# A two-block network on one core: the low parts of the second mixer's gate, value and key weights move from VectorE to GpSimd

**Profiler page.** How to read it: one execution, slowest core, us unless ns; L and a number is a source line. 1 busy time by engine, 2 the same in 40 slices (tenths; PEclk the granted TensorE clock), 3 DMA queues, 4 the chain that set the end, 5 groups by cost and what they waited for, 6 DMA issues and landing times.

```text
span 1363.9 us, 18289 instructions
## 1 busy us (share of the span) xinstructions
PE 1307.9 (96%) x7056; PEld 900.1 (66%) x7056; DVE 667.5 (49%) x1154; ACT 468.6 (34%) x722; POOL 76.4 (6%) x81
## 2 busy tenths in 40 slices
PE   6999999999999999999999999989999998999997
PEld 6988887955655444454444454448966686799986
DVE  5575678632435323222223222237876777765552
ACT  5455574311122211111111111125333675654442
POOL 5640200100000000000000000000000000000000
PEclk9999999999999999999999999999999999999999
DMA  9553748939654699999999999994414433555540
GB/s 353 208 185 132 246 139 289 358 105 350 226 210 185 256 429 429 428 429 428 429 429 429 428 429 429 428 403 169 155 62 148 176 124 124 185 185 186 186 154 31
DMA packets 102254, 363.88 MB, mean 267 GB/s; under 512 B 4034, under 2 KB 29893, under 8 KB 89840
## 3 DMA queue, kind: packets, MB, share of 16 engines
q1 hardware_dynamic: 98880, 353.91, 66.8%
q0 software_dynamic: 3120, 9.05, 2.1%
q10 hardware_dynamic: 192, 0.06, 0.0%
HBM read 361.96 MB, written 1.05 MB: 266 GB/s over the span
## 4 chain that ended last, share of the span: by engine, by line
PE 65%; DMA 22%; DVE 7%; ACT 2%; issue 2%; SPq 0%; ACTq 0%; DVEq 0%
PE bank L494 33%; DMA ring<-in_w 22%; PE bank L880 8%; PE bank L1217 4%; PE bank L564 4%; PE bank L573 2%; DVE ring_parts L1265 2%; PE bank L898 2%; PE bank L808 1%; PE bank L1029 1%; PE bank L856 1%; PE bank L555 1%; PE bank L595 1%; DMA ring<-in_w_xkv 1%; ACT ring_parts L2045 1%
## 5 line engine op out<-in xcount | busy, mean ns | idle before, releaser
L2045 ACT ACTIVATE ring_parts<-ring 128x1024 fp32r<-128x1024 f32 x210 | 218.0, 1057 | 224.1 <-PE bank L494 198.7
L1265 DVE TENSOR_TENSOR ring_parts<-ring,ring_parts 128x1024 fp32r<-128x1024 f32 x190 | 228.4, 1224 | 121.6 <-ACT ring_parts L2045 118.4
L880 PE MATMUL bank<-ring,arena 128*64 128x512 f32 x512 | 226.1, 594 | 12.5 <-DMA ring<-in_w 11.8
L494 PE MATMUL bank<-ring_parts,arena_parts 128*128 128x512 f32 x896 | 230.5, 393 | 6.2 <-DVE ring_parts L1265 4.1
L881 PE MATMUL bank<-ring,arena 128*64 128x512 f32 x512 | 226.5, 595 | 0.0
L494 PEld LDWEIGHTS bank<-ring_parts,arena_parts 128*128 128x128 f32 x896 | 167.2, 189 | 44.4 <-DVE ring_parts L1265 6.8
L494 PE MATMUL bank<-arena_parts,ring_parts 128*128 128x256 f32 x1376 | 178.3, 287 | 2.7 <-DVE arena_parts L1271 2.4
L494 PEld LDWEIGHTS bank<-arena_parts,ring_parts 128*128 128x128 f32 x1376 | 174.0, 196 | 3.2 <-DVE arena_parts L1271 2.8
L880 PEld LDWEIGHTS bank<-ring,arena 128*64 128x64 f32 x512 | 67.6, 137 | 153.6 <-issue 153.6
L494 PE MATMUL bank<-ring_parts 128*128 128x512 f32 (+1 forms) x624 | 117.2, 346 | 3.3 <-DVE ring_parts L1265 2.1
L898 PE MATMUL bank<-ring,arena 128*64 128x512 f32 x512 | 113.4, 595 | 1.1 <-DMA ring<-in_w 1.1
(11 more groups left out here) (376 smaller groups left out, 1393.8 us busy)
## 6 DMA issues: line engine op xcount, KB each, us to landing
ring<-in_w SPq DMA_DIRECT2D x96, 2048.0 KB, 16.9
ring<-in_w_in SPq DMA_DIRECT2D x27, 2048.0 KB, 9.1
ring<-in_w_ada SPq DMA_DIRECT2D x12, 2048.0 KB, 8.4
ring<-in_w_ffn_gate SPq DMA_DIRECT2D x11, 1024.0 KB, 5.4
ring<-in_w_ffn_up SPq DMA_DIRECT2D x11, 1024.0 KB, 7.9
ring<-in_w_ffn_down SPq DMA_DIRECT2D x5, 2048.0 KB, 8.3
ring<-in_w_xkv SPq DMA_DIRECT2D x4, 2048.0 KB, 16.3
ring<-in_w_out SPq DMA_DIRECT2D x4, 2048.0 KB, 14.4
```

The lines of the kernel that those rows point to most:

```text
L494: mm = pe.matmul(ps[:, o:o + width], *pair, start=(o == 0 and kk == 0 and ha + hw == 0), stop=(kk == kn - 1 and (ha, hw) == terms[-1] and ...
L880: pe.matmul(PS[2][0:C, :], xgT[:, k, j, :], w1u[:, k, :], start=(k == 0), stop=(k == KD - 1))
L1265: dve.tensor_tensor(low, src, high, ALU.subtract).then_inc(low_ready, 1)
L2045: act.activation(high, src, ACT.Copy).then_inc(high_ready, 1)
```

**Starting point.**

| | us |
|---|---|
| median of 3 executions | 1368.06 |
| lowest and highest | 1365.46, 1374.89 |
| the profiled execution, its own time | 1365.64 |
| its span in the profile | 1363.9 |
| PE busy | 1307.9 (96%) |
| PE weight loads busy | 900.1 (66%) |
| DVE busy | 667.5 (49%) |
| ACT busy | 468.6 (34%) |
| POOL busy | 76.4 (6%) |

**Task.**

```python
h = modulate(rmsnorm_2(x, g_mix_pre[layer]), sh1, sc1)
proj = h @ w_in[layer]                       # 1024 x 5120: hyena 1536, q, k, v 512 each, gates 2048
y_hy = hyena_branch(proj[..., :OFF_Q], *hy_p) @ w_hy_up[layer]
q = rope_2d(proj[..., OFF_Q:OFF_K]..., row, col)
k = rope_2d(proj[..., OFF_K:OFF_V]..., row, col)
v = proj[..., OFF_V:OFF_G]...
...
o = diff_attention(q, k_all, v_all, lam)
y_att = heads_out(o, subln_g, lam_init) @ w_att_up[layer]
g_hy, g_att = jnp.split(jax.nn.sigmoid(proj[..., OFF_G:]), 2, axis=-1)
mixed = (g_hy * y_hy + g_att * y_att) @ w_out[layer]
```

**Modification.** The list of units whose low parts GpSimd forms is now by name: in1 to in5 as before, and p3, p5, p6, p7, p8, p9. GpSimd takes the 24 new quarters one after the other, after its last table write and ahead of the load of one row table; TensorE waits for them on GpSimd's counter; VectorE skips them, and its calls of `split_low` between the filter and attention steps are gone. The number of quarters and the high parts on ScalarE stay as they are.

```diff
--- before.py
+++ after.py
@@ -319,7 +319,10 @@
 
 
         bank_full = [sem(f"bank_full{b}") for b in range(8)]
-        POOL_LOWS = range(4, 24)
+        POOL_UNITS = [f"in{j}" for j in range(1, 6)] + ["p3", "p5", "p6", "p7", "p8", "p9"]
+
+        def pool_quarters(n):
+            return sum(entry[0] in POOL_UNITS for entry in SPLIT[:n])
         part_read = sem("part_read")
         high_ready, low_ready = sem("high_ready"), sem("low_ready")
         act_high, act_low = sem("act_high"), sem("act_low")
@@ -461,10 +464,11 @@
 
             def quarter_low(name, q):
                 n = quarter_at(name, q)
-                if n in POOL_LOWS:
-                    pe.wait_ge(s["pool_low"], n - POOL_LOWS[0] + 1)
+                on_pool = pool_quarters(n + 1)
+                if name in POOL_UNITS:
+                    pe.wait_ge(s["pool_low"], on_pool)
                 else:
-                    pe.wait_ge(low_ready, n + 1 if n < POOL_LOWS[0] else n + 1 - len(POOL_LOWS))
+                    pe.wait_ge(low_ready, n + 1 - on_pool)
 
             def quarter_ready(name, q):
                 quarter_high(name, q)
@@ -1256,9 +1260,9 @@
 
                 for _ in range(count):
                     n = lows[0]
-                    lows[0] += 1
-                    if lows[0] == POOL_LOWS[0]:
-                        lows[0] += len(POOL_LOWS)
+                    while n < len(SPLIT) and SPLIT[n][0] in POOL_UNITS:
+                        n += 1
+                    lows[0] = n + 1
                     if n < len(SPLIT):
                         src, low, high = quarter(n)
                         dve.wait_ge(high_ready, n + 1)
@@ -1819,14 +1823,12 @@
             split_low()
             convolve3(4)
             convolve3(5)
-            split_low(2)
             for t in range(NT):
                 ps = full(dve, f"utok{t}0")
                 did(dve.tensor_copy(UT[:, t, 0:512], ps[:]), free(f"utok{t}0"))
             emptied(dve, "p4_0", "p4_1")
             dve.wait_ge(s["rope_in"], 32)
             rotate(Kall)
-            split_low(2)
             dve.wait_ge(s["rowsh_in"], 16)
 
             def filtered(o):
@@ -1852,20 +1854,15 @@
                     did(dve.tensor_tensor(Z[:, t, :], Ytmp[:, t, :], UT[:, t, (o + 1) * 512:(o + 2) * 512], ALU.mult), s["Z_ready"])
 
             filtered(0)
-            split_low(1)
             gated_on(0)
-            split_low(3)
             emptied(dve, "p3_0", "p3_1")
             rotate(Q)
             filtered(1)
-            split_low(2)
             gated_on(1)
-            split_low(1)
 
             def tile_places(k):
                 return [(slice(None), slice(0, 4), slice(t * P, (t + 1) * P)) for t in range(NT)]
             split_banks(["zT0", "zT1"], zT_parts, tile_places(4))
-            split_low(2)
 
             def columns(n):
                 o = 8 + 8 * (n % 2)
@@ -1896,15 +1893,13 @@
             for n in range(H * NT):
                 if n + 1 < H * NT:
                     maxima(n + 1)
-                split_low(1)
                 if n + 1 < H * NT:
                     differ(n + 1)
                 if n:
                     attended(n - 1)
-            split_low(1)
             attended(H * NT - 1)
             did(dve.tensor_scalar(Oc, O, 2.0 ** 80, -2.0 ** 80, ALU.min, ALU.max), s["O_clamped"])
-            split_low(3)
+            split_low(1)
             dve.wait_ge(s["O_rms"], 1)
             did(dve.tensor_scalar(stat[:, 40:48], stat[:, 32:40], 2.0 ** 128 * OSCALE ** 2, OSCALE, ALU.is_lt, ALU.mult))
             did(dve.tensor_scalar(stat[:, 32:40], stat[:, 32:40], 1.0 / DV, EPS * OSCALE ** 2, ALU.mult, ALU.add), s["O_ms"])
@@ -2512,10 +2507,13 @@
                     src = src[0].rearrange("(r p) -> r p", p=P)
                 pool.dma_start(sheet[o:o + n, :], src).then_inc(s["sheet2_in"], 16)
 
-            for n in POOL_LOWS:
-                src, low, high = quarter(n)
-                pool.wait_ge(high_ready, n + 1)
-                pool.tensor_tensor(low, src, high, ALU.subtract).then_inc(s["pool_low"], 1)
+            def pool_lows(names):
+                for n, entry in enumerate(SPLIT):
+                    if entry[0] in names:
+                        src, low, high = quarter(n)
+                        pool.wait_ge(high_ready, n + 1)
+                        pool.tensor_tensor(low, src, high, ALU.subtract).then_inc(s["pool_low"], 1)
+            pool_lows(POOL_UNITS[0:5])
 
             for h in range(H):
                 full(pool, f"mrow{h}")
@@ -2564,6 +2562,7 @@
             emptied(pool, *jobs_of("xout", 2, 2))
             did(pool.iota(rt[:, 704:736], [[1, NE]], base=0, channel_multiplier=0, allow_small_or_imprecise_dtypes=True), s["order_ready"])
 
+            pool_lows(POOL_UNITS[5:])
             pool.wait_ge(s["Z_ready"], 4)
             pool.dma_start(rows[:, 3, :], w["g_ffn_post_2"].broadcast_to([P, D])).then_inc(s["rowsh_in"], 16)
```

**Forecast.** TensorE was taken to set the pace between 985 and 1125 us; closing idle gaps of 1.07 + 1.16 = 2.2 us takes 1368.06 to 1365.8 us, with a range of 1361 to 1371.

**After the run.** Run time went up by 1.1%.

The changed kernel took 1383.53 us (median of 4, 1381.18 to 1386.74) where the kernel before took 1368.05 us (median of 4): ratio 1.0113, 95% interval 1.0074 to 1.0152. That is 15 us slower, where 2 us faster was forecast. The profiled execution took 1381.18 us with a span of 1379.5 us, 15.6 us more than before.

What follows compares the result with a forecast made beforehand.

Steps and rivals of the forecast that it cites:

- so I expect no slower VectorE: Whole kernel: VectorE's low parts averaged 1224 ns with GpSimd's 20 beside some, so VectorE's slowing was put at nothing.
- The gain of 1.07 us ahead of the second inverse transform: Filter stage: without three low parts (3.50 us) before q's rotation and the second filter product, TensorE's 1.07 us idle closes.
- The gain of 1.16 us in the attention loop: Attention loop, 1064.08 us: a VectorE low part behind a maximum holds TensorE's filler by 1.16 us; GpSimd has it done before.
- The gap that the prediction held fixed at 0.91 us: Middle of the attention loop: TensorE's gap of 0.91 us is ScalarE's eviction and stays.
- The step that GpSimd keeps up with TensorE: Changed stretch: GpSimd needs 2.44 us per quarter, TensorE at least about 2.75 and 5.4 in the attention loop.
- The rival that the prediction named: High parts come just in time; 24 quarters each show 1.21 us, 29 us, about 1395 us; slower by over 1%: 0.04.

**Why the prediction was wrong.**

The main cause: GpSimd's subtraction reads SBUF, and VectorE instructions with two SBUF inputs wait for it until it ends, up to 2.4 us each. In the filter stage these stalls delayed VectorE's filter products and TensorE waited for them, 6.02 and 4.49 us where it had waited 1.07, and then ran at half clock for a while (2.3 and 1.7 us more). With the 24 new subtractions replaced by pairs of memsets, which read nothing, the kernel took 1367.4 us beside 1366.6 for the kernel before, so all but about 1 us of the 15 comes of GpSimd's reading. With only the 12 subtractions of the filter stage on GpSimd it took 1379.6 us, with only the 12 of the attention loop 1371.0.

- **The step that failed: "so I expect no slower VectorE".** The prediction put the slowing of VectorE at nothing, and in its place VectorE needed 22 us more for the work that it kept; four rope products alone took 9.48 us for 0.90. The prediction took VectorE's mean of 1224 ns per low part over the whole kernel as evidence, because GpSimd's first 20 subtractions lay in the same kernel. None of those VectorE low parts ran beside one of GpSimd's: between 20.65 and 87.72 us VectorE had no low part, and GpSimd's ran from 21.82 to 85.1. A mean over instances that never overlap says nothing of overlap. The trace of before had the answer in another place. VectorE's timeline there, operations of 4 partitions by 256 on SBUF data:

```profile
...
66.96 2.59 DVE L1369 TENSOR_TENSOR rows<-rows 4x256 f32<-4x256 f32 x1
69.58 2.77 DVE L1370 TENSOR_TENSOR_SCAN rows<-rows 4x256 f32<-4x256 f32 x1
72.39 2.30 DVE L1371 TENSOR_SCALAR rows<-rows 4x256 f32<-4x256 f32 x1
74.73 2.50 DVE L1372 TENSOR_TENSOR rows<-rows 4x256 f32<-4x256 f32 x1
```

and GpSimd's, in the same kernel:

```profile
...
66.87 14.99 POOL L2518 TENSOR_TENSOR ring_parts<-ring,ring_parts 128x1024 fp32r<-128x1024 f32 x6 [2.77 <-ACT ring_parts L2045]
...
```

  The same size took 0.28 us (a tensor_scalar at 61.05 us, while GpSimd was idle), 0.41 us (a tensor_tensor at 65.80) and 0.68 us (a scan at 66.25, before GpSimd's next subtraction); it takes 2.3 to 2.8 us as long as GpSimd subtracts without a pause. The tensor_scalar is held too, though it has one SBUF input. The sharpest form of the evidence is the size: 4x256 or 128x128 elements take what one GpSimd instruction takes. The Trainium skill states the rule, in "SBUF — State Buffer", section "Who interferes with whom": a VectorE instruction with two SBUF inputs contends with a GpSimd instruction that reads SBUF, not with one that only writes it, through a shared read interface that is held for the whole instruction. This case's runs agree on all three points: 2.43 us for a rope product beside a subtraction, 0.28 us beside a memset, 0.74 us on average beside subtractions of a quarter of the size.

- **The gain of 1.07 us ahead of the second inverse transform missed by its sign.** VectorE did start the rotation of q 3.4 us earlier after the gating, but the stalls up to the filter product were 2.0, 2.2, 1.4 and 1.3 us, 6.9 in all, and the wait grew by the difference, to 4.49. With memsets in place of the subtractions it closed, as forecast: the mechanism of that term was right where VectorE isn't blocked. The first inverse transform, which waited for nothing before, wasn't in the sum at all: four stalled rope products (8.6 us more) and two stalled steps of the filter product (2.6 us more) lay ahead of it. Against these 11.2 us stood a slack of 1.2 us, 2.4 us of low parts that were gone, and 1.5 us for which VectorE had waited for TensorE's forward transform; that leaves about the 6.0 us that TensorE waited.

- **The gain of 1.16 us in the attention loop was taken back some 17 us later.** The filler that a late low part had held started at once. But the loop there is paced by a chain of VectorE and ScalarE: maxima, exponentials, difference. In the kernel before, VectorE's low part lay inside its wait for the exponentials:

```profile
...
1063.88 0.17 DVE L1879 TENSOR_SCALAR stat<-stat 128x2 f32<-128x2 f32 x1
1064.08 1.23 DVE L1265 TENSOR_TENSOR ring_parts<-ring,ring_parts 128x1024 fp32r<-128x1024 f32 x1
1065.79 0.17 DVE L1884 RECIPROCAL stat<-stat 128x2 f32<-128x2 f32 x1 [0.48 <-ACT actT L2369]
...
```

  With memsets and no low part on VectorE, the same place is a plain wait:

```profile
...
1061.61 0.17 DVE L1876 TENSOR_SCALAR stat<-stat 128x2 f32<-128x2 f32 x1
1063.59 0.17 DVE L1881 RECIPROCAL stat<-stat 128x2 f32<-128x2 f32 x1 [1.81 <-ACT actT L2364]
...
```

  From the end of the scaling (TENSOR_SCALAR) to the reciprocal it is 1.74 us with the low part and 1.81 us without. Taking the low part out speeds up nothing in the loop; TensorE runs ahead and waits later, 2.27 us for the eviction of the gates where it had waited 1.16 and 0.91. The gap that the prediction held fixed at 0.91 us was thus not independent of the gap that it removed. In the changed kernel the small scaling of the maxima (L1876, one SBUF input) was held too, until GpSimd's subtraction ended. VectorE's and GpSimd's timelines, then L1876 with min/median/max in ns, where it took 169 to 171 before:

```profile
...
1080.90 0.97 DVE L1876 TENSOR_SCALAR stat<-stat 128x2 f32<-128x2 f32 x1
...
```

```profile
...
1079.48 2.36 POOL L2515 TENSOR_TENSOR ring_parts<-ring,ring_parts 128x1024 fp32r<-128x1024 f32 x1 [10.47 <-ACT ring_parts L2040]
...
```

```profile
...
L1876 DVE TENSOR_SCALAR stat<-stat x8: 169/380/968, 1071.8 to 1110.6; 128x2 f32<-128x2 f32 x8
...
```

  Over four steps of the loop (start to start of the maxima) that made 21.04 us for 19.12, and the late wait 3.49 us; with memsets the four steps took 19.78 us and the wait was 2.27. With only the attention part's 12 quarters moved the kernel lost 4.8 us.

- **The step that GpSimd keeps up with TensorE held.** Its subtractions took 2.45 us on average, and TensorE waited for none. The rival that the prediction named, late low parts with 1395 us, didn't happen; the loss came by an engine that the change had relieved.

- **TensorE's clock was left out of the sum.** Behind the wait of 6.02 us the granted clock was 0.50, that is 1.2 GHz, and it was back at 2.4 GHz 6 us later. The three waits that grew cost 5.6 us in slower matmuls beside 11.2 us of idle time, half as much again.

**What to carry to other kernels.**

Before moving work to GpSimd, list what VectorE does beside it: where GpSimd's instruction reads SBUF, each VectorE operation with two SBUF inputs, and a tensor_scalar from SBUF to SBUF as well, is priced at up to one whole GpSimd instruction, however small it is, and only the ones ahead of a wait of the bottleneck count. If the work must go there, cut it into short instructions (cutting each subtraction into four took the loss from 15 to 4 us here), or put it beside VectorE operations that have one of their inputs in PSUM, which kept their 0.69 us here. And take evidence on overlap only from instances that did overlap: find them in the two timelines, not in a mean.

**What the runs showed of the hardware.**

- Behind GpSimd subtractions that follow one another without a pause, VectorE gets one instruction in for each: four operations that take 0.90 us together took 9.48 us. GpSimd is held less in return: 2.87 us at the most for 2.40, and with the subtractions cut in four 1.72 us at the most for 0.73.
- A memset of GpSimd doesn't hold `tensor_tensor`, but it holds a `tensor_scalar` from SBUF to SBUF: the one of 128x1024 (L1901) took 1.07 us beside memsets, 2.08 beside subtractions and 0.69 alone.
- A wait of 2.27 us in the attention loop (with the memsets) had 12 matmuls behind it that took 4.58 us for 3.0, at a granted clock of 0.58 in their first 2.2 us; the waits of 1.07, 0.91 and 1.16 us in the kernel before slowed the matmuls behind them by no more than 0.1 us.
